# Attention of a two-layer MLA + NSA transformer: PSUM banks in rings, softmax factors applied to the attention outputs

## What was changed

The probabilities stay unnormalised. For each group of four units VectorE takes one reciprocal of the collected row sums and spreads the factors (times the gates) to 128x512; TensorE transposes them in four matmuls, ScalarE copies them back out of PSUM, and VectorE multiplies the group's transposed output by them. For NSA the two branches and the compressed part are added in SBUF, no longer in PSUM. Scores go round three banks, transposes round two (three late in the layer), head by head where a unit is wide, and ScalarE copies a wide unit in two instructions. The items use banks 5 and 7 by a table, with some steps moved and with waits on single earlier items.

```diff
-ITEMS = [("c", 0), ("c", 1), ("q", 0), ("k", 0), ("q", 1), ("q", 2), ("q", 3), ("k", 1)]
+ITEMS = [("c", 0), ("c", 1), ("k", 0), ("q", 0), ("q", 1), ("q", 2), ("q", 3), ("k", 1)]
+ITEM_BANK = [5, 7, 5, 7, 7, 5, 5, 5]
-ITEM_STEP = [3, 5, 10, 12, 14, 16, 17, 23]
+ITEM_STEP = [3, 5, 9, 10, 12, 13, 15, 22]
-CS_STEP, BACK_STEP, CS_MAX_STEP, CS_SCALE_STEP, PC_STEP = [15, 18], [19, 20], 21, 23, [25, 26]
+HID_BANK, HIDT_BANK, KVC_BANK, CS_BANK, BACK_BANK, PC_BANK = 5, 7, 5, 7, [5, 7], 5
+CS_STEP, BACK_STEP, CS_MAX_STEP, CS_SCALE_STEP, PC_STEP = [14, 17], [19, 20], 21, 23, [25, 26]
+def ring(uses, banks):
+    table, last = {}, {}
+    for use, allowed in uses:
+        bank = min((b for b in allowed), key=lambda b: (last[b][0] if b in last else -1, b))
+        table[use] = bank, (last[bank][1] if bank in last else None)
+        last[bank] = len(table), use
+    return table
...
+TURN_USES = [(use, (3, 4) if s <= PC_STEP[1] else (3, 4, 5) if s < U else (4, 5)) for s in range(T_LAG, U + LAG)
...
 # ScalarE
                 def exps(u):
                     n = (unit(u)[0] + 1) * P
-                    act.wait_ge(max_done, at(max_done, l, u + 1))
-                    for s in range(2):
-                        row = probs[:, u % 3, s, 0:n]
-                        last = activate(row, row, ACT.Exp, scale=-1.0,
-                                        bias=nmax[:, u % 4, s:s + 1], accum_out=rsum[:, u % 4, s:s + 1])
-                    last.then_inc(exp_done, 1)
+                    for h in range(2):
+                        row = probs[:, u % 3, h, 0:n]
+                        act.wait_ge(max_done, at(max_done, l, 2 * u + h + 1))
+                        activate(row, row, ACT.Exp, scale=-1.0, bias=nmax[:, u % 4, h:h + 1],
+                                 accum_out=rsum[:, u // T % 2, unit(u)[0], h:h + 1]).then_inc(exp_done, 1)
-                def evac_pt(u):
...
+                def evac_turn(u):
...
+                    if big(u):
+                        activate(pt_half(u)[:, 0, 0:blocks, q:q + P],
+                                 ps[:, bank, 0:blocks * P].rearrange("p (b q) -> p b q", q=P), ACT.Copy).then_inc(pt_act, 1)
+                        act.wait_ge(t_done, at(t_done, l, turns(u, 1)))
+                        activate(pt_half(u)[:, 1, 0:blocks, q:q + P],
+                                 ps[:, TURN_BANK[u, 1][0], 0:blocks * P].rearrange("p (b q) -> p b q", q=P), ACT.Copy)\
+                            .then_inc(pt_second, 1)
+                    else:
+                        activate(pt_half(u)[:, :, 0:blocks, q:q + P],
+                                 ps[:, bank, 0:2 * blocks * P].rearrange("p (a b q) -> p a b q", a=2, q=P), ACT.Copy)\
+                            .then_inc(pt_act, 1)
+                def evac_factors(g):
+                    act.wait_ge(fac_done, at(fac_done, l, g + 1))
+                    activate(onorm[:, g % 2, :], ps[:, FAC_BANK[g][0], :], ACT.Copy).then_inc(fac_out, 1)
 # VectorE
-                def scale_probs(u):
-                    n = (unit(u)[0] + 1) * P
-                    dve.wait_ge(exp_done, at(exp_done, l, u + 1))
-                    v.reciprocal(rinv[:, u % 4, :], rsum[:, u % 4, :]).then_inc(dve_chain, 1)
...
+                def factors(g):
+                    dve.wait_ge(exp_done, at(exp_done, l, 2 * T * (g + 1)))
+                    v.reciprocal(fac[:, :, :], rsum[:, g % 2, :, :]).then_inc(dve_chain, 1)
...
+                def normalize(g):
+                    f = onorm[:, g % 2, :]
+                    if g >= H // 2 and g % 2 == 1:
+                        dve.wait_ge(cmp_done, at(cmp_done, l, (g - H // 2) // 2 + 1))
+                        f0 = onorm[:, 0, :]
+                        tt(f0, ps[:, 6, :], f0, ALU.add).then_inc(dve_chain, 1)
+                    dve.wait_ge(pv_done, at(pv_done, l, 2 * g + 2))
+                    dve.wait_ge(fac_out, at(fac_out, l, g + 1))
+                    tt(f, ps[:, out_bank(g), :], f, ALU.mult).then_inc(on_done, 1)
+                    if g >= H // 2 and g % 2 == 1:
...
+                        tt(f, f, f0, ALU.add).then_inc(sum_done, 1)
 # TensorE
                 def turn(u):
-                    pe.wait_ge(p_done, at(p_done, l, u + 1))
-                    if u >= 1:
-                        pe.wait_ge(pt_done, at(pt_done, l, u))
...
+                    for h in range(2):
+                        pe.wait_ge(exp_done, at(exp_done, l, 2 * u + h + 1))
+                        if h == 0 or big(u):
+                            turn_read(TURN_BANK[u, h][1])
...
+                def spread(g):
+                    pe.wait_ge(fac_ready, at(fac_ready, l, g + 1))
...
+                    for i in range(T):
+                        last = nc.tensor.transpose(ps[:, bank, i * P:(i + 1) * P], onorm[:, g % 2, i * P:(i + 1) * P],
+                                                   ident[:, :])
                 def item(n):
-                    kind, i = ITEMS[n]
-                    if n >= 1:
-                        pe.wait_ge(it_act, at(it_act, l, n))
-                        pe.wait_ge(it_dve, at(it_dve, l, n))
+                    (kind, i), bank = ITEMS[n], ITEM_BANK[n]
```

More of the change, by code:

```diff
@@ L110, with turn_uses @@
 WOUT_STEP = [U_MLA + 4 * T, U_MLA + 5 * T, U_MLA + 6 * T, U_MLA + 7 * T]
-ITEM_STEP = [3, 5, 10, 12, 14, 16, 17, 23]
+ITEM_STEP = [3, 5, 9, 10, 12, 13, 15, 22]
 HID_STEP, HIDT_STEP, KVC_STEP = 7, 8, 11
-CS_STEP, BACK_STEP, CS_MAX_STEP, CS_SCALE_STEP, PC_STEP = [15, 18], [19, 20], 21, 23, [25, 26]
+HID_BANK, HIDT_BANK, KVC_BANK, CS_BANK, BACK_BANK, PC_BANK = 5, 7, 5, 7, [5, 7], 5
+CS_STEP, BACK_STEP, CS_MAX_STEP, CS_SCALE_STEP, PC_STEP = [14, 17], [19, 20], 21, 23, [25, 26]
+NG = U // T
+def turn_uses(u):
+    return [(u, 0), (u, 1)] if ORDER[u % T] >= 2 else [(u, 0)]
+def ring(uses, banks):
[5 more added lines that the diff above has]
+    return table
+SCORE_USES = [(use, (0, 1, 2)) for s in range(U + LAG)
+              for use in (turn_uses(s) if s < U else []) +
+              ([("f", (s - T_LAG) // T)] if s >= T_LAG and (s - T_LAG) % T == T - 1 and s < U else [])]
+TURN_USES = [(use, (3, 4) if s <= PC_STEP[1] else (3, 4, 5) if s < U else (4, 5)) for s in range(T_LAG, U + LAG)
+             for use in (turn_uses(s - T_LAG) if s < U + T_LAG else []) +
+             ([("f", NG - 1)] if s == U + T_LAG - 1 else [])]
+SCORE_BANK = ring(SCORE_USES, 3)
+TURN_BANK = ring(TURN_USES, 3)
+FAC_BANK = [(TURN_BANK if g == NG - 1 else SCORE_BANK)["f", g] for g in range(NG)]
+LAST_TURN_ON_3 = [use for use, _ in TURN_USES if TURN_BANK[use][0] == 3][-1]
 PER_LAYER = {
@@ L351, in hybrid_layers @@
         exp_done = sem("exp_done")
-        p_done = sem("p_done")
         t_done = sem("t_done")
-        pt_done = sem("pt_done")
+        pt_act = sem("pt_act")
+        pt_second = sem("pt_second")
+        fac_ready = sem("fac_ready")
+        fac_done = sem("fac_done")
+        fac_out = sem("fac_out")
+        on_done = sem("on_done")
+        cmp_done = sem("cmp_done")
+        sum_done = sem("sum_done")
         pv_done = sem("pv_done")
@@ L554, in half_blocks, with turns, big, pt_second_count @@
             return max(unit(u)[0], unit(u - 1)[0]) + 1
[L556 to L561, removed]
-            n = (unit(u)[0] + 1) * P
-            if u >= U_MLA and 2 * n <= S:
-                return ps[:, 2 * (u % 2), 0:2 * n].rearrange("p (a n) -> p a n", a=2)
-            return ps[:, 2 * (u % 2):2 * (u % 2) + 2, 0:n]
+        def turns(u, h):
+            return 6 * (u // T) + [0, 2, 4, 5][u % T] + h + 1
+        def big(u):
+            return unit(u)[0] >= 2
+        def pt_second_count(u):
+            return 2 * (u // T) + u % T + 1
+        def score_place(u, h):
+            n = (unit(u)[0] + 1) * P
+            return ps[:, SCORE_BANK[u, h][0], 0:n] if big(u) else ps[:, SCORE_BANK[u, 0][0], h * n:(h + 1) * n]
+        def out_place(pair):
+            return pair % 2 if pair < H // 2 else 1
+        def out_bank(g):
+            return 6 if g < H // 2 else 6 + g % 2
         @block.gpsimd
@@ new lines, in evac_turn @@
+                def evac_turn(u):
+                    blocks, q = unit(u)[0] + 1, unit(u)[0] % 2 * P
+                    act.wait_ge(t_done, at(t_done, l, turns(u, 0)))
+                    if u >= T:
+                        act.wait_ge(pv_done, at(pv_done, l, u // 2 - 1))
+                    bank = TURN_BANK[u, 0][0]
+                    if big(u):
[9 more added lines that the diff above has]
+                            .then_inc(pt_act, 1)
@@ L818, in item_hi @@
                     ins.then_inc(it_act, 1)
-                for s in range(U + LAG):
+                for s in range(U + LAG + 2):
                     if s < len(STEP_PROJ):
@@ L825, in _ @@
                     if 0 <= s - T_LAG < U:
-                        evac_pt(s - T_LAG)
+                        evac_turn(s - T_LAG)
+                    if LAG <= s < U + LAG and (s - LAG) % T == T - 1:
+                        evac_factors((s - LAG) // T)
```

(150 more changed lines are left out.)

169 lines of the change are left out of this document (84 added, 85 removed).

## The computation

```python
def mla_attention(...):
    def block(args):
        i, qi = args
        qpos = i * Q_BLOCK + jnp.arange(Q_BLOCK)
        logits = jnp.einsum('bqhd,bkhd->bhqk', qi, k) * scale
        p = masked_softmax(logits, kpos[None, :] <= qpos[:, None])
        return jnp.einsum('bhqk,bkhd->bqhd', p.astype(v.dtype), v)

def nsa_attention(...):
    def block(args):
        ...
        pc = masked_softmax(lc, cmp_end[None, :] <= qpos[:, None])
        o_cmp = jnp.einsum('bghqc,bcgd->bqghd', pc.astype(v_cmp.dtype), v_cmp)
        ...
        o_slc = jnp.einsum('bghqn,bgqnd->bqghd', ps.astype(v_sel.dtype), v_sel)
        ...
        o_win = jnp.einsum('bghqk,bkgd->bqghd', pw.astype(vw.dtype), vw)
        o = gi[..., 0:1] * o_cmp + gi[..., 1:2] * o_slc + gi[..., 2:3] * o_win

x = x + jnp.concatenate([o_mla, o_nsa], axis=-1) @ w_out[l]
```

## Baseline

| | |
|---|---|
| measured, median of 3 | 1405.76 us (1397.05 to 1406.35) |
| profiled execution | 1406.01 us, span 1404.2 us, mean granted clock 0.969 |
| TensorE matmul busy | 1298.5 us (92%) |
| VectorE busy | 736.5 us (52%) |
| ScalarE busy | 646.3 us (46%) |
| chain that ended last | TensorE 80%, VectorE 10%, ScalarE 5%, issue 3% |

### Profiler output for the unedited kernel

The page is one execution under the profiler, slowest core; times in us unless marked ns, Lnnn a source line. Parts: engine busy times, 40 slices in busy tenths (PEclk is TensorE's granted clock), DMA queues, the critical chain, the costliest instruction groups (busy, mean ns, idle before and its releaser), DMA issues.

```text
span 1404.2 us, 18323 instructions
## 1 busy us (share of the span) xinstructions
PE 1298.5 (92%) x6530; PEld 1061.5 (76%) x6530; DVE 736.5 (52%) x1394; ACT 646.3 (46%) x1150; POOL 65.8 (5%) x153
## 2 busy tenths in 40 slices
PE   5999768899999999999999977789999999999995
PEld 5996455578888888888889854556888888888884
DVE  6436457825555555633363565675355555564333
ACT  4336456824554544423252564576345444453232
POOL 1003001001000000000000400100000000000000
PEclk9999879999999999999999998899999999999998
DMA  6330100123233333332133110001233333323211
GB/s 206 107 92 1 61 0 1 46 83 92 87 95 90 90 106 103 105 97 98 51 101 99 50 60 1 1 16 60 61 105 90 90 106 104 90 90 120 94 56 60
DMA packets 121479, 107.55 MB, mean 77 GB/s; under 512 B 3874, under 2 KB 110980, under 8 KB 121424
## 3 DMA queue, kind: packets, MB, share of 16 engines
q1 hardware_dynamic: 119200, 102.71, 23.9%
q0 software_dynamic: 1360, 3.45, 0.9%
q10 hardware_dynamic: 864, 0.66, 0.2%
HBM read 104.71 MB, written 2.10 MB: 76 GB/s over the span
## 4 chain that ended last, share of the span: by engine, by line
PE 80%; DVE 10%; ACT 5%; issue 3%; DMA 1%; POOL 0%; SPq 0%; ACTq 0%; POOLq 0%; DVEq 0%
PE ps L1284 23%; PE ps L1285 23%; PE ps L1286 23%; PE ps L1447 3%; DVE probs L1080 3%; PE ps L1430 2%; ACT probs L785 2%; PE ps L1482 1%; DMA raw<-in_w_in_dram 1%; DVE probs L960 1%; ACT probs_t L795 1%; DVE x L980 1%; DVE probs L1098 1%; PE ps L1436 1%; PE ps L1435 1%
## 5 line engine op out<-in xcount | busy, mean ns | idle before, releaser
L1284 PE MATMUL ps<-ht_hi,w_hi 128*128 128x512 f32 (+2 forms) x776 | 298.6, 385 | 2.5 <-DVE w_lo L531 2.5
L1285 PE MATMUL ps<-ht_lo,w_hi 128*128 128x512 f32 (+2 forms) x776 | 297.3, 383 | 0.0
L1286 PE MATMUL ps<-ht_hi,w_lo 128*128 128x512 f32 (+2 forms) x776 | 297.1, 383 | 0.0
L531 DVE TENSOR_TENSOR w_lo<-raw,w_hi 128x1024 fp32r<-128x1024 f32 (+4 forms) x196 | 218.8, 1140 | 105.7 <-ACT w_hi L524 96.2
L524 ACT ACTIVATE w_hi<-raw 128x1024 fp32r<-128x1024 f32 (+4 forms) x196 | 187.1, 982 | 104.0 <-PE ps L1286 100.5
L1229 DVE SCALAR_TENSOR_TENSOR conv<-ps,cols,conv 128x510 f32<-128x510 f32 (+1 forms) x176 | 127.7, 746 | 182.9 <-ACT conv L885 175.6
L1284 PEld LDWEIGHTS ps<-ht_hi,w_hi 128*128 128x128 f32 x776 | 146.8, 189 | 30.8 <-DVE w_lo L531 2.9
L1285 PEld LDWEIGHTS ps<-ht_lo,w_hi 128*128 128x128 f32 x776 | 146.9, 189 | 28.3 <-issue 0.5
L1286 PEld LDWEIGHTS ps<-ht_hi,w_lo 128*128 128x128 f32 x776 | 147.0, 189 | 27.8
L1284 PE MATMUL ps<-w_hi,ht_hi 128*128 128x430 f32 (+1 forms) x392 | 148.6, 379 | 4.7 <-DVE ht_lo L967 4.0
L1285 PE MATMUL ps<-w_lo,ht_hi 128*128 128x430 f32 (+1 forms) x392 | 145.5, 371 | 0.0
(11 more groups left out here) (170 smaller groups left out, 1585.0 us busy)
## 6 DMA issues: line engine op xcount, KB each, us to landing
raw<-in_ffn_w_up_dram SPq DMA_DIRECT2D x88, 512.0 KB, 4.4
raw<-in_ffn_w_down_dram SPq DMA_DIRECT2D x44, 512.0 KB, 3.7
raw<-in_w_in_dram SPq DMA_DIRECT2D x32, 430.0 KB, 3.4
raw<-in_w_out_dram SPq DMA_DIRECT2D x16, 512.0 KB, 3.8
raw<-in_nsa_cmp_w_dram SPq DMA_DIRECT2D x8, 512.0 KB, 3.8
x<-in_x_dram SPq DMA_DIRECT2D x4, 512.0 KB, 6.4
out_dram<-probs SPq DMA_DIRECT2D x4, 512.0 KB, 2.6
raw<-in_mla_w_uq_dram SPq DMA_DIRECT2D x4, 384.0 KB, 3.0
```

The lines of the kernel that those rows point to most:

```text
L531: last = nc.vector.tensor_tensor(d(w_lo)[:, :, d0:d1], r(raw)[:, :, r0:r1], d(w_hi)[:, :, d0:d1].bitcast(F32), ALU.subtract)
L1284: mm(o, lhs[0], rhs[0], start=start, stop=False)
L1285: mm(o, lhs[0], rhs[1], start=False, stop=False)
L1286: return mm(o, lhs[1], rhs[0], start=False, stop=stop)
```

## Timing with the edit

The edit saved 4.3% of the run time.

The changed kernel takes 1341.24 us (1341.16 to 1341.39, 4 runs) against 1401.64 us in the same comparison (1397.05 to 1406.35, 4 runs): a ratio of 0.957, 95% interval 0.953 to 0.961. That is 60 us; the forecast was 28.

The account below looks back on a forecast made before the run. TensorE's hand-over waits and reduced clock were taken to bound the early steps, where no engine is full, and nearly full ScalarE the later ones. 1406 - 37 + 10 gave about 1378 us, range 1354 to 1395 us.

Parts of the forecast that it names:

- 37 us gained in the first 27 steps of both layers: Early attention steps of each layer: fewer TensorE waits and a higher granted clock, 18.5 us per layer, 37 for both.
- 10 us lost to ScalarE in the later ones: Later NSA steps: ScalarE, nearly full, gains 0.9 us a group, 11 us a layer, of which 5 was charged.
- The main cause: Early attention steps: TensorE waits for bank 7 to be emptied; banks 5 and 7 end or overlap most such waits.
- The three waits behind that term: Early attention steps: TensorE waits for VectorE to empty bank 7, costing 2.47, 2.19 and 3.23 us.
- not by 12: Between 140 and 212 us: 12 of the 18.8 us that TensorE idles were to go.
- about 0.9: Same early stretch: granted clock rising from 0.79 to about 0.9 would shrink TensorE's 53 busy us by another 6.5.
- VectorE's relief cannot be used up there: Later NSA steps: taking work off VectorE was to gain no time there; no gain was counted.
- the scaling delay the items: Early steps: two 0.62 us scaling instructions per 512-wide unit delayed transposes and the items queued behind them on VectorE.

## Looking back

### Why the prediction was right in direction and main place, and wrong in size and in the later steps

The forecast was 1378 us, from 37 us gained in the first 27 steps of both layers and 10 us lost to ScalarE in the later ones (1406 - 37 + 10 gives 1379). The measured time is 1341.24 us. In the profiled executions, cut at first row maxima of units, layer 0 gained 2.1 us in units 0 to 8, 26.2 in units 8 to 24 and 4.8 in units 24 to 47, and layer 1 the same. That is 66 us in the attention of both; the whole span became 64.6 us shorter.

- **The main cause, that the NSA preparations passed one PSUM bank one after the other, was named rightly.** With these preparations put back on one bank and their old steps and waits, and all else of the change kept, the kernel took 1380.0 us: 38.8 of the 60.4 us are gone. Units 8 to 24 of layer 0 then take 72.3 us, against 52.6 in the changed kernel and 78.8 before. Of the two edits within it the second bank is the larger (21.6 us if it comes alone, 27.3 if it comes last), the wider spacing of the steps the smaller (11.5 alone, 17.2 last).
- **The three waits behind that term were read as waits for the bank, and two of them were not only that.** The waits of 2.47 and 3.23 us stand before the compressed scores, which take the queries (`qs`) as their operand. With two banks and the old steps TensorE still waits there, 1.69 and 2.82 us; with both edits these waits are gone. So the wider steps were needed for them, and the forecast had counted a second bank and waits on single items alone.
- **The size of that term was too small: 18.5 us per layer were forecast, 26.2 came.** The idle time of TensorE in units 8 to 24 fell by 15.5 us and not by 12. And the granted clock rose from 0.80 not to "about 0.9" but to 1.00, and TensorE's busy time fell by 10.7 us and not 6.5. The clock has two levels here, 1.2 and 2.4 GHz, and 0.80 is their mix. What full clock is worth shows in one shape, the score matmuls with 512 columns in units 8 to 24, mean 809 ns before:

```profile
L1430 PE MATMUL ps<-km,qm 128*128 128x512 f32 x8 | 5.4, 809 | 0.0
```

and 593 ns in the changed kernel, the same eight:

```profile
L1531 PE MATMUL ps<-km,qm 128*128 128x512 f32 x8 | 3.8, 593 | 0.0
```

The Trainium skill, page "TensorE: Matmul & The Clock Gate", Part 1, says that the array's clock is held at half unless recent activity releases it. The traces of these two kernels agree: 0.80 where TensorE idled 19.7 of 78.8 us, 1.00 where it idles 4.2 of 52.6.

- **The step that failed by sign is ScalarE.** It was called nearly full in the later steps and was charged 10 us. Its added work was sized well: a copy of factors takes 600 ns, and splitting two wide copies adds about 0.33 us (609 + 599 - 1026 and 483 + 475 - 812 ns), 0.93 us for four units against 0.9 forecast. But in units 32 to 47 ScalarE was busy 31.32 of 37.54 us (83%), less than VectorE (32.58 us), so it had room. It is now busy 32.13 of 35.44 (91%), and the stretch is shorter. Units 24 to 47 gained 4.8 us per layer where a loss of 5 was forecast: together some 20 us of the error.
- **What set the pace there were hand-overs between three engines, not one full engine, and the forecast had no term for them.** With each engine made to wait for both heads of a wide unit, and no work added, units 24 to 47 took 61.3 us in layer 0 (61.1 before, 56.3 in the changed kernel) and the whole kernel 1362.1 us. So the signals head by head hold 20.9 us of the result. The wait that came back is not that of before, though: there TensorE waited for VectorE's row maxima (3.3 us in 6 waits), and in the kernel before for ScalarE's copies of transposes. Waits of TensorE in units 24 to 47 (us in total, times, longest), the first line in the kernel before, the second in the changed one:

```profile
PE ps L1447 <- ACT probs_t L795: 9.3, 15, 1.4
...
PE ps L1597 <- DVE onorm L1182: 5.5, 3, 1.8
```

In the changed kernel the wait for copies is gone. It stays gone, but for 0.6 us, when both heads are awaited, so it probably went with the transposes on a ring of banks and the split copies. What these are worth by themselves was not measured. The second line is a new wait of the changed kernel: TensorE waits for VectorE's sums of outputs, which moved from PSUM to SBUF.

- **"VectorE's relief cannot be used up there" was wrong as well.** With the probabilities scaled between exponential and transpose again, the kernel took 1374.7 us, 33.5 more than the changed one. Of that, 19.0 us are lost in units 24 to 47 of the two layers (67.9 us in layer 0, 63.8 in layer 1, against 56.3; VectorE was busy 92% of units 32 to 47 in layer 0). In units 8 to 24, where the forecast saw the scaling delay the items, it cost 5.4 us in layer 0 and 6.8 in layer 1. The 33.5 us are probably more than the early scaling costs by itself: that run also kept the added sums of outputs on VectorE, and its scaling waits for the exponentials of both heads.

The three losses (38.8, 33.5 and 20.9 us) sum to 93.2, more than the gain of 60.4. In part that is because the rest of the change costs time: with one bank, old steps and early scaling, the kernel took 1416.3 us, 0.9% more than before. In part the losses overlap, since the early scaling also takes away a hand-over by head. Which share of the cost is the sums in SBUF, for which TensorE now waits, and which the fourth score bank given up was not tried.

### What to carry to other kernels

Count a PSUM bank as a hand-over: side work that all passes one bank runs as a chain through three engines, and a second bank and some more steps between producer and user were worth 39 us here. Ask of each wait whether it is for the bank or for an operand: the second bank left two waits for operands (1.69 and 2.82 us), which more steps removed. An engine's busy share does not by itself price work added to it. ScalarE, busy 83% of a stretch, got 0.93 us more for every four units, and the stretch still fell from 37.5 to 35.4 us as waits elsewhere went; what the 0.93 us cost alone was not run. VectorE, brought from 76% to 92% of that stretch by the early scaling, went with a growth from 35.4 to 40.0 us. And where TensorE's clock is granted in part, removed waits can count more than once: from the kernel before to the changed one, 10.7 us of TensorE's busy time went along with 15.5 us of idle time.

### What the runs showed of the hardware that was not expected

The granted clock did not need long waits to fall. In the run with early scaling it was 0.75 in units 24 to 32 of layer 0 (27.87 us, TensorE busy 23.11), where the longest wait shown in TensorE's timeline is 1.98 us; in the kernel before it was 0.80 in units 8 to 24 with waits up to 3.23 us.

Nor did it follow the sum of TensorE's idle time. In units 8 to 24 of layer 0 TensorE idled 13.0 us with the preparations on one bank at their old steps, and the clock was 0.82 and 0.80 in the two halves; on one bank at the new steps it idled 13.6 us, and the clock was 0.95 and 0.94. Layer 1 shows the same: 13.0 us with 0.86 and 0.84, and 13.2 us with 0.91 and 1.00. So what the new steps alone won was not idle time: TensorE's busy time fell by 7.6 us in layer 0 and 4.3 in layer 1. And the clock came back almost wholly with half of the repair: 0.94 to 0.95 in layer 0 with either the second bank or the new steps, 1.00 with both.
